# Attention values one slot behind the turning of the probabilities, and the low parts of the MLP weights on VectorE

## The chip, the core and the metric

The kernel runs on one core of one Trainium2 chip. The time is the device time of one execution in microseconds, the median of three runs. The engines are TensorE (PE; its weight loads are PEld), VectorE (DVE), ScalarE (ACT), GpSimd (POOL) and SyncE (SP), which here issues the loads of the weights.

## The reference

Two transformer blocks follow each other on 512 tokens of width 1024, in float32. The first has a gated linear recurrence and a sliding-window attention, a squared-ReLU MLP of width 4096 and a gated per-layer input. The second block has two layers. The mixer of layer 0 (`mixer_ab`) has eight heads of a dilated mixture and eight latent heads (low-rank q and kv, RMS-normalised, then expanded); the mixer of layer 1 (`mixer_c`) has eight differential heads. Behind each mixer come a layer norm, a convolutional ffn of width 2816, a second layer norm and a gated per-layer input.

```python
def dense_attention(q, k, v, scale):
    ...
        s = jnp.einsum("bhqd,bhkd->bhqk", qi, kf) * scale
        return jnp.einsum("bhqk,bhkd->bhqd", jax.nn.softmax(s, axis=-1), vf)
...
def diff_attention(q, k, v, lam):
    ...
        s = jnp.einsum("bhcqd,bhckd->bhcqk", qi, kf) * (dh ** -0.5)
        a = jax.nn.softmax(s, axis=-1)
        return jnp.einsum("bhqk,bhkd->bhqd", a[:, :, 0] - lam * a[:, :, 1], vf)
...
def conv_ffn(x, w_gate, w_up, conv_w, conv_b, w_down):
    ...
    return (jax.nn.gelu(c) * u) @ w_down
...
    cq = rms_norm(h[..., o3:o4], q_norm, RMS_EPS)
    ckv = rms_norm(h[..., o4:o5], kv_norm, RMS_EPS)
...
            hm = _rmsnorm(x, g_mlp[l])
            x = x + jnp.square(jax.nn.relu(hm @ w_up[l])) @ w_down[l]
```

## The kernel before

Float32 precision is made from three matmuls: every operand is split into a rounded high part and the low rest, and a product adds high by high (L1192), low by high (L1193) and high by low (L1194) in a PSUM bank. Activations stay in SBUF. The weights stream through 360 chunks of eight 128x128 tiles: SP loads a chunk into one of three raw slots (`RAW_SLOTS`), ACT writes its high part (`w_hi`, L1335) into one of four split slots (`SPLIT_SLOTS`), and POOL subtracts to get its low part (`w_lo`, L1850). The low part frees the raw slot for the load three chunks on.

The program is written out by a planner in Python (`make_plan`) as one list of steps, and each engine takes its own steps from that list in that order. What an engine does is thus fixed before the run; between engines there are only semaphores. `Plan.bank` hands out PSUM banks of a range, and the step that next writes a bank waits for the event named as its last reader. `Plan.later(n, fn)` puts a step n weight products further on. `weave` mixes several generators into one order in proportion to their numbers of steps; a third number in a stream is the share of the stretch at which that stream begins.

The stages that matter here, by start in the trace: MLP of block 1 (560 to 960 us), `mixer_ab` (1000 to 1368), layer norm and ffn of layer 0 (1368 to 1750), `mixer_c` (1815 to 2110), layer norm and ffn of layer 1 (2110 to 2490).

Both mixers are loops over slots, a head (unit) each. In one slot three units are woven: the projections of one unit (weight products, rotation, splits), the softmax of an earlier one (scores on PE, L1715 maxima, exponentials on ACT L1451, probabilities L1724 or L1729 on DVE), and the value product of a still earlier one. The value product first has to turn the probabilities, four times: PE transposes a 128x512 tile in four matmuls into bank 5 or 6 (L1198, the *turn*), ACT rounds the high part from the bank (`pt_hi`, L1360), DVE subtracts the low part (`pt_lo`, L1538; the fourth tile is held in `a_hi`, `a_lo` or `h_hi`, `h_lo`), and then come the products with the values (`v_hi`, `v_lo`), *pv* 0 to 3, into bank 7. Before the change `times_values` yields the four turns and then the four pv of one unit in the same slot. `head_values` and `diff_values_split` transpose v of a head into a bank (a *turn_v*) and split it. `norm_latents` makes the root mean squares of the two latents (sums on PE, L1236) and is chained ahead of the first latent head. In the layer norms DVE centers a tile (L1762), scales it (L1774) and takes the low part (L1780) that PE waits for.

```python
    def times_values(unit, units, probs, vv, first, last, room, bank_free):
...
        for ct in range(8):
            if ct < 4:
...
    def later(self, products, fn):
        self.due.append([products, fn])
...
        key = slot_after[x]
        return key is None or (key[1] < c if key[0] == "w_used" else events.chunk_at[key] < c)
```

The last line decides where, in the order of an engine, chunk x is split: as soon as, by the list, the chunk that had its split slot before has been used, which is at the first product of chunk x-3.

## Time and profile before

| what | value |
|---|---|
| median of 3 runs | 2542.35 us (2542.28 to 2543.19) |
| the profiled execution's own time | 2548.16 us |
| its span | 2546.8 us |
| mean granted TensorE clock | 0.974 |
| busy PE, DVE, ACT, POOL | 2379.2, 1104.6, 1056.7, 1097.2 us |

The span runs from the first to the last instruction of the profiled execution; 1.36 us of its time lie around it. The busy times are sums over the whole program. A page of the profile shows them by engine, and the trace can be asked for any stretch: which engine was busy, what a group of instructions took, and what ended an engine's idle time.

### The profile page before, as it was taken

What the parts mean: (1) busy time and instruction counts of PE and PEld (TensorE: products, weight loads), DVE (VectorE), ACT (ScalarE), POOL (GpSimd) and SP (SyncE); (2) the same over time, 40 slices, a digit from 0 to 9 for tenths busy, and PEclk for the clock granted to TensorE, in tenths of its full rate; (3) what the DMA queues carried; (4) which work ended last, traced back from release to release, by engine and by line L of the source; (5) the groups of instructions that cost most, each with busy time, mean ns of one, the idle gap of its engine ahead of it and who ended that gap; (6) DMA issues with size and microseconds to landing.
All of it is one profiled execution on the core that took longest, in us unless ns stands there. A gap on an engine that the chain in (4) does not pass through costs nothing.

```text
span 2546.8 us, 27255 instructions
## 1 busy us (share of the span) xinstructions
PE 2379.2 (93%) x10316; PEld 1871.8 (73%) x10316; DVE 1104.6 (43%) x1898; ACT 1056.7 (41%) x1687; POOL 1097.2 (43%) x543
## 2 busy tenths in 40 slices
PE   5889998999999998997889999999899999999998
PEld 3657776888888886665667888887666667888886
DVE  4567365332231234555655323125466655222235
ACT  4444267433332343444444423235355554323234
POOL 5332344564444455322234434444544444444462
...
GB/s 134 42 34 50 83 75 74 101 99 108 91 96 107 96 94 75 34 49 39 25 39 63 108 87 108 99 100 79 76 52 50 50 58 84 107 92 99 91 101 65
DMA packets 56722, 198.29 MB, mean 78 GB/s; under 512 B 6417, under 2 KB 6929, under 8 KB 56593
## 3 DMA queue, kind: packets, MB, share of 16 engines
...
q8 instruction: 83, 1.36, 0.2%
q14 instruction: 47, 0.38, 0.0%
...
## 4 chain that ended last, share of the span: by engine, by line
PE 62%; DVE 19%; ACT 11%; issue 4%; POOL 3%; DMA 0%; DVEq 0%; ACTq 0%; POOLq 0%
PE bank L1192 20%; PE bank L1194 19%; PE bank L1193 19%; DVE stats_sb L1715 2%; POOL w_lo L1850 2%; ACT w_hi L1335 2%; PE bank L1198 2%; DVE t_tiles L1724 1%; DVE pt_lo L1538 1%; DVE t_tiles L1704 1%; ACT t_tiles L1385 1%; ACT pt_hi L1360 1%; POOL m_tiles L1891 1%; ACT x_resid L1484 1%; DVE x_resid L1774 1%
## 5 line engine op out<-in xcount | busy, mean ns | idle before, releaser
L1850 POOL TENSOR_TENSOR w_lo<-w_raw,w_hi 128x1024 fp32r<-128x1024 f32 x359 | 862.6, 2406 | 1116.8 <-ACT w_hi L1335 1061.7
L1192 PE MATMUL bank<-a_hi,w_hi 128*128 128x512 f32 x1512 | 619.3, 410 | 30.2 <-POOL a_lo L1878 13.2
L1193 PE MATMUL bank<-a_lo,w_hi 128*128 128x512 f32 x1512 | 598.6, 396 | 0.0
L1194 PE MATMUL bank<-a_hi,w_lo 128*128 128x512 f32 x1512 | 598.4, 396 | 0.0
L1192 PE MATMUL bank<-h_hi,w_hi 128*128 128x512 f32 x1296 | 517.6, 399 | 15.1 <-ACT w_hi L1335 5.5
L1194 PE MATMUL bank<-h_hi,w_lo 128*128 128x512 f32 x1296 | 506.5, 391 | 0.0
L1193 PE MATMUL bank<-h_lo,w_hi 128*128 128x512 f32 x1296 | 506.5, 391 | 0.0
L1335 ACT ACTIVATE w_hi<-w_raw 128x1024 fp32r<-128x1024 f32 x339 | 354.9, 1050 | 324.5 <-PE bank L1194 308.8
L1192 PEld LDWEIGHTS bank<-a_hi,w_hi 128*128 128x128 f32 x1512 | 290.0, 192 | 107.0 <-issue 35.3
L1194 PEld LDWEIGHTS bank<-a_hi,w_lo 128*128 128x128 f32 x1512 | 289.4, 191 | 62.5
L1193 PEld LDWEIGHTS bank<-a_lo,w_hi 128*128 128x128 f32 x1512 | 290.3, 192 | 59.1 <-issue 3.9
L1192 PEld LDWEIGHTS bank<-h_hi,w_hi 128*128 128x128 f32 x1296 | 244.3, 188 | 76.7 <-issue 17.8
L1193 PEld LDWEIGHTS bank<-h_lo,w_hi 128*128 128x128 f32 x1296 | 244.6, 189 | 52.4 <-issue 3.8
L1194 PEld LDWEIGHTS bank<-h_hi,w_lo 128*128 128x128 f32 x1296 | 244.4, 189 | 51.6
L1693 DVE SCALAR_TENSOR_TENSOR x_resid<-x_resid,bank 128x512 f32<-128x512 f32 x104 | 71.1, 685 | 342.7 <-PE bank L1194 342.7
L1538 DVE TENSOR_TENSOR pt_lo<-bank,pt_hi 128x512 fp32r<-128x512 f32 x100 | 69.0, 691 | 123.2 <-ACT pt_hi L1360 114.1
L1198 PE MATMUL bank<-mats,t_tiles 128*128 128x128 f32 x496 | 81.6, 290 | 33.4 <-DVE t_tiles L1724 17.7
L1787 DVE SCALAR_TENSOR_TENSOR t_tiles<-bank,vec,t_tiles 128x511 f32<-128x511 f32 x44 | 33.0, 749 | 177.6 <-ACT t_tiles L1489 177.6
L1198 PEld LDWEIGHTS bank<-mats,t_tiles 128*128 128x128 f32 x496 | 63.6, 149 | 60.8 <-DVE t_tiles L1724 22.3
L1360 ACT ACTIVATE h_hi<-t_tiles 128x512 fp32r<-128x512 f32 x54 | 34.1, 632 | 135.7 <-DVE t_tiles L1793 40.2
L1489 ACT ACTIVATE t_tiles<-bank,vec 128x512 f32<-128x512 f32 x44 | 34.2, 778 | 116.8 <-PE bank L1194 116.8
L1793 DVE TENSOR_TENSOR t_tiles<-t_tiles,bank 128x512 f32<-128x512 f32 x44 | 30.2, 687 | 118.8 <-PE bank L1194 115.0
...
## 6 DMA issues: line engine op xcount, KB each, us to landing
w_raw<-in_weights SPq DMA_DIRECT2D x359, 512.0 KB, 3.5
...
```

The costliest lines, as they stand in the source:

```text
L1192: pe.matmul(out, w_parts[0], x_parts[0], start=start, stop=False)
L1193: pe.matmul(out, w_parts[0], x_parts[1], start=False, stop=False)
L1194: return pe.matmul(out, w_parts[1], x_parts[0], start=False, stop=stop)
L1198: done = pe.transpose(out[:, i * P:(i + 1) * P], tile, ident)
L1335: act.activation(hi, raw[:, x % RAW_SLOTS, :], ACT.Copy).then_inc(*up("w_rounded_act", "w_hi", x))
L1360: act.activation(pair(s.buf)[0][rows], ap(s.tmp)[rows], ACT.Copy).then_inc(*up("act_rounded", "hi", op, i))
L1489: act.activation(ap(s.buf), bank, ACT.Identity, bias=col("ffn_conv_b", layer * FT2 + ft), scale=col("ffn_conv_w", (layer * 3 + 1) * FT2 + ...
L1538: dve.tensor_tensor(lo[rows], ap(s.tmp)[rows], f32(hi[rows]), ALU.subtract).then_inc(*up("dve_rest", "lo", op, i))
L1693: dve.scalar_tensor_tensor(x_sb[:, n, :], x_sb[:, n, :], s.arg, bank, ALU.mult, ALU.add).then_inc(*up("dve_value", "x", stage, n))
L1715: dve.tensor_reduce(st[:, 0:1], bank, AX.X, ALU.max, negate=True).then_inc(*up("dve_value", "nmax", *s.key))
L1787: dve.scalar_tensor_tensor(y[:, 1:S], bank[:, 0:S - 1], taps[0], y[:, 1:S], ALU.mult, ALU.add).then_inc(*up("dve_value", "ffn_left", layer ...
L1850: pool.tensor_tensor(lo, raw[:, x % RAW_SLOTS, :], f32(hi), ALU.subtract).then_inc(*up("w_rest", "w_lo", x))
```

## The change

There are four parts.

1. In the MLP of block 1 and in both ffn's `w_lo` is written by DVE, with one subtraction of 128x1024 per chunk (196 chunks); POOL keeps the other 163. A step `rest_by` in the list switches this.
2. For the latent heads and the differential heads, the four pv of a unit stand one slot behind its turns, and mix with the turns of the next unit as pv, pv, turn, pv, turn, pv, turn, turn. The output is split, or copied out, directly behind pv 3. Both mixers have one slot more, and `turn_v` comes later.
3. `norm_latents` becomes `first_latent`: the squares of kv come first, then the splits and the root of q, and the root of kv goes between the first head's q products and kv products.
4. For the eight units of the dilated mixture the order turns, then pv stays, but starts at 0.12 of the slot rather than at 0.05.

```diff
@@ -605,6 +605,7 @@
     ple_tile, ple_square, ple_finish = rms_norm("ple", h, lambda k: ("x", "down3", k), (("tile", "w_ple_gate0", 7),),
                                                 (("ple_in", 0, 7),))
     n_grp = D_FF1 // D
+    p.add("rest_by", arg="dve")
...
@@ -678,23 +680,32 @@
         waiting()
         yield
 
-    def times_values(unit, units, probs, vv, first, last, room, bank_free):
-
-        moved = []
-        for ct in range(8):
-            if ct < 4:
-                key = (unit, ct)
-                b, before = p.bank(5, 7, ("lo", "pt", key))
-                p.add("turn", unit, ct, n=ct, bank=b, buf=tuple(probs), before_bank=before, before=units)
-                dst = room[ct]
-                p.split("pt", key, dst, ("bank", b), (("turned", unit, ct),), (("pv", unit, ct),), lo="dve")
-                moved.append(dst)
-            else:
-                c = ct - 4
-                before = p.this_bank(7, *bank_free) if c == 0 and first else ()
-                p.add("pv", unit, c, n=c, buf=moved[c], tmp=vv, before_bank=before, first=first and c == 0,
-                      last=last and c == 3)
+    def turn_probs(unit, units, probs, room):
+
+        for ct in range(4):
+            b, before = p.bank(5, 7, ("lo", "pt", (unit, ct)))
+            p.add("turn", unit, ct, n=ct, bank=b, buf=tuple(probs), before_bank=before, before=units)
+            p.split("pt", (unit, ct), room[ct], ("bank", b), (("turned", unit, ct),), (("pv", unit, ct),), lo="dve")
             yield
+
+    def times_values(unit, vv, first, last, room, bank_free, use):
+
+        for c in range(4):
+            before = p.this_bank(7, *bank_free) if c == 0 and first else ()
+            p.add("pv", unit, c, n=c, buf=room[c], tmp=vv, before_bank=before, first=first and c == 0, last=last and c == 3)
+            if c == 3:
+                use()
+            yield
+
+    def in_turn(pvs, turns):
+
+        for stream in (pvs, pvs, turns, pvs, turns, pvs, turns, turns):
+            if stream is not None:
+                next(stream, None)
+                yield
+        for stream in (pvs, turns):
+            if stream is not None:
+                yield from stream
 
     def qkv_of(prefix, n, op, src, dst, dst_free, values, s0, s1):
         banks = {}
...
 
+    def mixture_room(i):
+        return [*pt, h[7] if i < 8 else a[6]]
+
+    def mixture_turns(i):
+        return turn_probs(i, (("probs", i, 3),), t[4 * (i % 2):4 * (i % 2) + 4], mixture_room(i))
+
     def mixture_values(i):
-        yield from times_values(i, (("probs", i, 3),), t[4 * (i % 2):4 * (i % 2) + 4], i % 2, i % 2 == 0, i % 2 == 1,
-                                [*pt, h[7] if i < 8 else a[6]], out_free(i))
-        if i % 2:
-            p.split("ab_att", i // 2, h[i // 2], ("bank", 7), (("pv", i, 3),), (("tile", "ab_w_out", 7),), lo="dve")
+        def split_pair():
+            if i % 2:
+                p.split("ab_att", i // 2, h[i // 2], ("bank", 7), (("pv", i, 3),), (("tile", "ab_w_out", 7),), lo="dve")
+
+        return times_values(i, i % 2, i % 2 == 0, i % 2 == 1, mixture_room(i), out_free(i), split_pair)
 
     q_mom = Moment("q_lat", [("rstd", 0)])
     kv_mom = Moment("kv_lat", [m[7]])
@@ -756,26 +774,28 @@
 
     lat_free = lambda i: (("tile", "ab_q_up", 7),) if i < QL else (("tile", "ab_kv_up", 7),)
 
-    def norm_latents():
+    def first_latent():
+
+
         kpe = QL + KVL
-        p.add("rotate_kpe", buf=m[kpe], tmp=m[6], before=(("latent", kpe),), before_tmp=p.take(m[6], ("kpe_rot",)))
+        for i in range(QL, QL + KVL):
+            gain_latent(kv_mom, i, ("kv_norm", i - QL))
         for i in range(QL):
             p.split("lat", i, a[i], m[i], (("gain_latent", i),), lat_free(i), lo="pool" if i % 2 else "dve")
         yield
+        q_mom.root(p.bank(0, 2, ("rstd", "q_lat")), 1.0 / Q_LORA, RMS_EPS, frees=(("q_up_in", 7),), over=B_DIM, step=m[6])
+        yield
+        p.add("rotate_kpe", buf=m[kpe], tmp=m[6], before=(("latent", kpe),), before_tmp=p.take(m[6], ("kpe_rot",)))
         for i in range(QL, QL + KVL):
-            gain_latent(kv_mom, i, ("kv_norm", i - QL))
             p.split("lat", i, a[i], m[i], (("gain_latent", i),), lat_free(i), lo="pool" if i % 2 else "dve")
-            yield
         p.split("lat", kpe, a[kpe], m[kpe], (("kpe_rot",),), (("kpe_copied", 1, 1),), lo="dve", rows=slice(B_NOPE, B_DIM))
         p.free[m[kpe]] = (("hi", "lat", kpe), ("lo", "lat", kpe))
         yield
-        yield
-        q_mom.root(p.bank(0, 2, ("rstd", "q_lat")), 1.0 / Q_LORA, RMS_EPS, frees=(("q_up_in", 7),), over=B_DIM, step=m[6])
+        p.add("root_table", before=(("rstd", "q_lat"), ("kpe_rot",)))
+        head = qkv_latent(0)
+        yield from some_of(head, QL)
         kv_mom.root(p.bank(0, 2, ("rstd", "kv_lat")), 1.0 / KV_LORA, RMS_EPS, frees=(("kv_up_in", 7),), step=m[6])
-        yield
-        yield
-        p.add("root_table", before=(("rstd", "q_lat"), ("kpe_rot",)))
-        yield
+        yield from head
 
     def qkv_latent(hh):
 
@@ -825,38 +845,43 @@
         elif slot < n_a + 1 + B_HEADS:
             part, steps = qkv_latent(slot - n_a - 1), 2 * head_steps
             if slot == n_a + 1:
-                part, steps = chained(norm_latents(), part), 3 * head_steps + 1
+                part, steps = first_latent(), 2 * head_steps + 4
         elif slot == n_a + 1 + B_HEADS:
...
-        soft, vals = slot - 2, slot - 3
+            part, steps = chained(some_of(steps_1, (KT - 1) * ahead_1 - KT), some_of(steps_2, 2 * ahead_2)), 12
+        else:
+            part, steps = some_of(steps_2, (KT - 3) * ahead_2), (KT - 3) * ahead_2
+        soft, turns, vals = slot - 2, slot - 3, slot - 4
         softmax = None if not 0 <= soft < n_ab else mixture_softmax(soft) if soft < n_a else latent_softmax(soft - n_a)
-        values = None if not 0 <= vals < n_ab else mixture_values(vals)
-        weave((part, steps), (softmax, 4), (values, 12 if slot == n_ab + 2 else 8, 0.05))
+        if 0 <= turns < n_a:
+            values = chained(mixture_turns(turns), mixture_values(turns))
+        else:
+            values = in_turn(mixture_values(vals) if n_a <= vals < n_ab else None, mixture_turns(turns) if 0 <= turns < n_ab else None)
+        weave((part, steps), (softmax, 4), (values, 8, 0.12 if turns < n_a else 0.05))
...
-        if n_a < slot <= n_a + B_HEADS:
-            j = slot - n_a - 1
-            p.later(1, lambda j=j: head_values(("ab", 8 + j), m[2 + j % 2], (("kv_up_in", j),), [(j % 2, slice(HD, P))],
-                                               lambda k: values_of(8 + j)))
+            values_ab(7)
+        if n_a + 2 <= slot < n_ab + 2:
+            j = slot - n_a - 2
+            p.later(2, lambda j=j: head_values(("ab", 8 + j), m[2 + j % 2], (("kv_up_in", j),), [(j % 2, slice(HD, P))],
+                                               lambda k: values_of(8 + j), (5, 7) if j == B_HEADS - 1 else (0, 2)))
@@ -1000,7 +1027,7 @@
         yield from qkv_of("c_", hh, "c", h, qk[2 * (hh % 2):2 * (hh % 2) + 2], (("scores", ("c", hh, 1), 3),), m[2], m[3], lambda: ("rstd", 0))
 
     def diff_values_split(hh):
-        b, before = p.bank(0, 2, ("lo", "c_vals", hh))
...
@@ -1034,13 +1061,11 @@
         waiting()
         yield
 
+    def diff_turns(hh):
+        return turn_probs(("c", hh), (("probs", ("c", hh, 1), 3),), t[4 * (hh % 2):4 * (hh % 2) + 4], [*pt, a[7]])
+
     def diff_values(hh):
-        unit = ("c", hh)
-        yield from times_values(unit, (("probs", ("c", hh, 1), 3),), t[4 * (hh % 2):4 * (hh % 2) + 4], hh % 2, True, True, [*pt, a[7]],
-                                (("diff_out", hh),))
-        p.add("diff_out", hh, n=hh, buf=m[4], before=p.take(m[4]))
         mom = Moment(("sub", hh), [m[5]])
-        mom.square(m[4], (("diff_out", hh),), None)
 
         def norm():
             mom.root(p.bank(5, 7, ("log", mom.norm)), 1.0 / P, LN_EPS, frees=(("sub_scaled", hh),))
+        def take_out():
+            p.add("diff_out", hh, n=hh, buf=m[4], before=p.take(m[4]))
+            mom.square(m[4], (("diff_out", hh),), None)
+            p.later(2, norm)
+
+        return times_values(("c", hh), hh % 2, True, True, [*pt, a[7]], (("diff_out", hh),), take_out)
+
+    for slot in range(C_HEADS + 3):
         if slot < C_HEADS:
             part, steps = qkv_diff(slot), 3 * KT
         elif slot == C_HEADS:
             p.flush()
             load_p(2, m[0:2])
+            p.later(6, lambda: diff_values_split(C_HEADS - 1))
             jobs_1, steps_1 = outputs_ahead("c_w_out", "c_att", a, "mix1", 0, ahead_1, 0, 2)
             part, steps = some_of(steps_1, KT), KT
-        else:
+        elif slot == C_HEADS + 1:
...
-              (diff_values(slot - 2) if 0 <= slot - 2 < C_HEADS else None, 14 if slot == C_HEADS + 1 else 9))
-        if slot < C_HEADS:
-            p.later(2, lambda hh=slot: diff_values_split(hh))
+              (diff_softmax(soft) if 0 <= soft < C_HEADS else None, 5),
+              (in_turn(diff_values(vals) if 0 <= vals < C_HEADS else None, diff_turns(turns) if 0 <= turns < C_HEADS else None), 8, 0.03))
+        if slot < C_HEADS - 1:
+            p.later(20, lambda hh=slot: diff_values_split(hh))
@@ -1517,6 +1553,10 @@
                         q.wait_ge(slot_after[x])
                     q.wait_ge(("load_w", x))
                     dve.tensor_copy(hi, raw[:, x % RAW_SLOTS, :]).then_inc(*up("w_rounded_dve", "w_hi", x))
+                if rester.get(x, "pool") == "dve":
+                    hi, lo = slot(slot_of[x])
+                    q.wait_ge(("load_w", x), ("w_hi", x))
+                    dve.tensor_tensor(lo, raw[:, x % RAW_SLOTS, :], f32(hi), ALU.subtract).then_inc(*up("w_rest_dve", "w_lo", x))
                 chunk[0] += 1
 
         n_mm = 0
@@ -1851,7 +1891,8 @@
 
         def rest_until(c):
             while chunk_free(chunk[0], c):
-                rest(chunk[0])
+                if rester.get(chunk[0], "pool") == "pool":
+                    rest(chunk[0])
                 chunk[0] += 1
 
         pool.memset(small[:, 0:1], RMS_EPS).then_inc(*up("pool_value", "eps", RMS_EPS))```

The number of matmuls does not change. Three places show what moves.

PE, a slot of the latent heads, `mixer_ab`: bank 7 collects the pv, banks 5 and 6 take the turns, `qk_hi` are the scores of another unit. Before, pv 2 and pv 3 of one unit, with the fourth turn of that same unit five products ahead of pv 3:

```order
L1192 MATMUL bank7<-pt_hi,v_hi 128x512
L1193 MATMUL bank7<-pt_lo,v_hi 128x512
L1194 MATMUL bank7<-pt_hi,v_lo 128x512
L1192 MATMUL bank4<-qk_hi 128x512
L1193 MATMUL bank4<-qk_lo,qk_hi 128x512
L1194 MATMUL bank4<-qk_hi,qk_lo 128x512
L1192 MATMUL bank7<-a_hi,v_hi 128x512
L1193 MATMUL bank7<-a_lo,v_hi 128x512
L1194 MATMUL bank7<-a_hi,v_lo 128x512
```

After, the same pv 2 and pv 3, which belong to the unit whose turns were done a slot earlier:

```order
L1228 MATMUL bank7<-pt_hi,v_lo 128x512
L1232 MATMUL bank5<-mats,t_tiles 128x128 x4
L1226 MATMUL bank3<-qk_hi 128x512
L1227 MATMUL bank3<-qk_lo,qk_hi 128x512
L1228 MATMUL bank3<-qk_hi,qk_lo 128x512
L1226 MATMUL bank7<-a_hi,v_hi 128x512
L1227 MATMUL bank7<-a_lo,v_hi 128x512
L1228 MATMUL bank7<-a_hi,v_lo 128x512
L1232 MATMUL bank6<-mats,t_tiles 128x128 x4
L1226 MATMUL bank4<-qk_hi 128x512
L1227 MATMUL bank4<-qk_lo,qk_hi 128x512
L1228 MATMUL bank4<-qk_hi,qk_lo 128x512
```

The turns 1 and 2 of the next unit have moved to both sides of pv 3, and pv 3 no longer stands a few products behind the turn that feeds it.

PE, a slot of `mixer_c`, around the turn_v of a head (`m_tiles`). Before:

```order
L1198 MATMUL bank6<-mats,t_tiles 128x128 x4
L1192 MATMUL bank0<-h_hi,w_hi 128x512
L1193 MATMUL bank0<-h_lo,w_hi 128x512
L1194 MATMUL bank0<-h_hi,w_lo 128x512
L1236 MATMUL bank5<-m_tiles,mats 128x512
L1198 MATMUL bank1<-mats,m_tiles 128x128 x4
L1294 MATMUL bank3<-qk_hi 128x512
```

After:

```order
L1232 MATMUL bank1<-mats,m_tiles 128x128 x4
L1226 MATMUL bank0<-h_hi,w_hi 128x512
L1227 MATMUL bank0<-h_lo,w_hi 128x512
L1228 MATMUL bank0<-h_hi,w_lo 128x512
L1232 MATMUL bank6<-mats,t_tiles 128x128 x4
L1226 MATMUL bank0<-h_hi,w_hi 128x512
L1227 MATMUL bank0<-h_lo,w_hi 128x512
L1228 MATMUL bank0<-h_hi,w_lo 128x512
L1226 MATMUL bank1<-h_hi,w_hi 128x512
```

The turn_v moved to the end of its slot; two products and a turn behind it, the next head's first product writes the same bank 1.

DVE, the layer norm ahead of the ffn of layer 0. Before:

```order
L1768 TENSOR_TENSOR t_tiles<-t_tiles 128x512
L1770 SCALAR_TENSOR_TENSOR t_tiles<-bank,t_tiles 128x512
L1762 SCALAR_TENSOR_TENSOR x_resid<-bank,x_resid 128x512 x3
L1774 SCALAR_TENSOR_TENSOR x_resid<-x_resid,vec,bank 128x512 x2
L1780 SCALAR_TENSOR_TENSOR a_lo<-x_resid,vec,a_hi 128x512
```

After:

```order
L1808 TENSOR_TENSOR t_tiles<-t_tiles 128x512
L1810 SCALAR_TENSOR_TENSOR t_tiles<-bank,t_tiles 128x512
L1802 SCALAR_TENSOR_TENSOR x_resid<-bank,x_resid 128x512 x3
L1559 TENSOR_TENSOR w_lo<-w_raw,w_hi 128x1024
L1814 SCALAR_TENSOR_TENSOR x_resid<-x_resid,vec,bank 128x512 x2
L1820 SCALAR_TENSOR_TENSOR a_lo<-x_resid,vec,a_hi 128x512
```

The low part of a chunk of gate weights, L1559, now stands between the centering and the scaling of the first tiles.

## Rows read from the trace of the kernel before

**Rows 1.** The page: busy time of PE, and the group of POOL's low parts.

```profile
PE 2379.2 (93%) x10316; PEld 1871.8 (73%) x10316; DVE 1104.6 (43%) x1898; ACT 1056.7 (41%) x1687; POOL 1097.2 (43%) x543
...
L1850 POOL TENSOR_TENSOR w_lo<-w_raw,w_hi 128x1024 fp32r<-128x1024 f32 x359 | 862.6, 2406 | 1116.8 <-ACT w_hi L1335 1061.7
```

**Rows 2.** Busy us of each engine (and instructions) by window, then granted clock, DMA.

```profile
600.00:650.00 50.00, 50.00 (x222) 41.39 (x221) 8.33 (x12) 13.24 (x15) 24.73 (x11) 1.00 0.36 113
900.00:950.00 50.00, 50.00 (x218) 40.71 (x217) 15.82 (x17) 22.18 (x31) 33.47 (x16) 1.00 0.38 115
...
1150.00:1200.00 50.00, 36.55 (x139) 24.94 (x137) 28.88 (x53) 21.90 (x41) 14.26 (x8) 0.83 0.13 42
1200.00:1250.00 50.00, 40.45 (x177) 31.37 (x177) 32.42 (x63) 24.02 (x51) 12.52 (x9) 0.88 0.07 21
1250.00:1300.00 50.00, 40.34 (x188) 32.02 (x189) 34.55 (x66) 22.83 (x50) 12.42 (x8) 0.92 0.09 27
...
1950.00:2000.00 50.00, 45.31 (x216) 31.91 (x216) 31.12 (x55) 27.61 (x55) 21.02 (x13) 1.00 0.15 43
```

**Rows 3.** DVE groups, 560 to 960 and 1400 to 1740: busy, mean ns, idle before.

```profile
L1538 DVE TENSOR_TENSOR a_lo<-t_tiles,a_hi 128x512 fp32r<-128x512 f32 x32 | 24.5, 766 | 47.7 <-ACT a_hi L1360 47.7
...
L1538 DVE TENSOR_TENSOR h_lo<-t_tiles,h_hi 128x512 fp32r<-128x512 f32 x22 | 19.2, 871 | 17.3 <-ACT h_hi L1360 17.3
...
L1821 DVE TENSOR_TENSOR t_tiles<-t_tiles,m_tiles 128x512 f32<-128x512 f32 x1 | 0.7, 691 | 0.0
```

**Rows 4.** Waits of PE, 1160 to 1320: total us, times, longest.

```profile
PE bank L1192 <- DVE a_lo L1538: 11.1, 6, 2.6
PE bank L1198 <- DVE t_tiles L1724: 9.4, 7, 3.2
PE bank L1236 <- DVE m_tiles L1546: 8.7, 1, 8.7
```

**Rows 5.** Timeline in the latent slots: start, us, engine, instruction [idle before, releaser].

```profile
1246.87 0.47 PE L1192 MATMUL bank<-a_hi,v_hi 128*128 128x512 f32 x1 [2.63 <-DVE a_lo L1538]
...
1260.67 0.58 ACT L1360 ACTIVATE a_hi<-bank 128x512 fp32r<-128x512 f32 x1
...
1261.35 0.69 DVE L1538 TENSOR_TENSOR a_lo<-bank,a_hi 128x512 fp32r<-128x512 f32 x1 [2.19 <-ACT a_hi L1360]
...
1262.19 0.47 PE L1192 MATMUL bank<-a_hi,v_hi 128*128 128x512 f32 x1 [1.85 <-DVE a_lo L1538]
```

**Rows 6.** Waits of PE in the dilated mixture, 1000 to 1160.

```profile
PE bank L1198 <- DVE t_tiles L1724: 9.1, 4, 4.1
```

**Rows 7.** Waits of PE in the differential heads, 1840 to 2040.

```profile
PE bank L1198 <- DVE t_tiles L1729: 8.7, 6, 2.3
PE bank L1240 <- ACT m_tiles L1455: 5.3, 5, 1.1
```

**Rows 8.** Timeline of PE: the first turn of two neighbouring differential slots.

```profile
1951.30 0.66 PE L1198 MATMUL bank<-mats,t_tiles 128*128 128x128 f32 x4 [1.27 <-DVE t_tiles L1729]
...
1982.54 0.66 PE L1198 MATMUL bank<-mats,t_tiles 128*128 128x128 f32 x4 [1.28 <-DVE t_tiles L1729]
```

**Rows 9.** Timelines of DVE, ACT, POOL and PE at the layer norm and ffn start.

```profile
1374.48 1.40 DVE L1774 SCALAR_TENSOR_TENSOR x_resid<-x_resid,vec,bank 128x512 f32<-128x512 f32 x2
1376.01 2.51 DVE L1780 SCALAR_TENSOR_TENSOR a_lo<-x_resid,vec,a_hi 128x512 fp32r<-128x512 f32 x1
...
1379.70 0.74 DVE L1780 SCALAR_TENSOR_TENSOR a_lo<-x_resid,vec,a_hi 128x512 fp32r<-128x512 f32 x1
...
1374.10 1.05 ACT L1335 ACTIVATE w_hi<-w_raw 128x1024 fp32r<-128x1024 f32 x1
...
1375.59 2.38 POOL L1850 TENSOR_TENSOR w_lo<-w_raw,w_hi 128x1024 fp32r<-128x1024 f32 x1 [9.00 <-ACT w_hi L1335]
1395.53 7.02 POOL L1850 TENSOR_TENSOR w_lo<-w_raw,w_hi 128x1024 fp32r<-128x1024 f32 x3 [17.56 <-ACT w_hi L1335]
...
1397.98 0.60 PE L1192 MATMUL bank<-a_hi,w_hi 128*128 128x512 f32 x1 [2.71 <-ACT w_hi L1335]
```

50 lines of the change are left out of this document (26 added, 24 removed).

## The prediction

> **What bounds the kernel now.** I began with the page. PE is busy for 2379.2 us, 93% of the span, and POOL's largest group is the low parts of the weights: 359 of them, 2.406 us each [rows 1]. So the kernel is bound by PE, and at most the 7% in which PE idles, and the time in which its clock is low, can be won without taking matmuls away, of which the change takes none. Next come windows, to see where the idle time lies. In the MLP PE is busy 50.00 of 50 us at granted clock 1.00, with 218 to 222 matmuls [rows 2]: nothing can be won there. In the latent stage it is busy only 36.55, 40.45 and 40.34 of 50 us, at clocks 0.83, 0.88 and 0.92; in the differential stage 45.31 of 50 at clock 1.00 [rows 2]. Then the waits of PE by what ended them. In the latent stage 11.1 us in six waits are pv 3 waiting for the low part of the fourth turned tile, 9.4 us in seven are the first turn waiting for probabilities, and 8.7 us is one wait for the sum of squares of the latents [rows 4]. In the dilated mixture 9.1 us go to turns that wait for probabilities [rows 6]; in the differential heads 8.7 us to turns and 5.3 us to the rotation [rows 7].
>
> **Latent slots.** Two neighbouring pv 3 start at 1246.87 and 1262.19, so a slot lasts 15.32 us [rows 5]. 100 us hold 6.53 slots; PE is busy 80.79 of them and DVE 66.97 [rows 2], which is 12.4 and 10.3 us per slot, PE's at a clock near 0.9. So neither fills the slot: PE waits for a chain. The chain is visible at 1260.67: ACT's high part 0.58, DVE's low part 0.69, then pv 3, which had waited 1.85 us [rows 5]; with work ahead of it on both queues, five products are not enough cover. One slot behind, pv 3 finds its tile made long before, so the six waits, 11.1 us, go. The first turn now stands behind two pv, 2 x 0.70 us of PE work (estimated from a product in the timeline: three matmuls at the rate of 222 in 50 us are 0.68 us), which covers most of the mean wait of (9.4 - 3.2) / 6 = 1.03 us; the 3.2 is the first unit, counted below. That is 17.3 us at most. What is late next: in a slot of 13 us DVE would be busy 10.3 / 13 = 79%, with maxima, probabilities, splits and rotations in one order, so that turns will wait for their bank's split, or scores for POOL's low part of q. The trace of before doesn't show that; the bounds are nothing returned and all returned. I take a quarter, 4.3 us: -13.
>
> **First latent head.** The 8.7 us is the sum over the latents waiting for DVE, and the 3.2 us the first turn behind it [rows 4]. With the squares of kv first, and the root of kv between the first head's q and kv products, other products stand where PE stood still; but the same DVE work must pass before the first head's scores. Bounds: 0 and -11.9. I take -5, a little under half, since DVE is already busy 28.88 of 50 us there [rows 2].
>
> **Clock.** At the clocks granted from 1150 to 1300, PE's busy time holds 36.55 x 0.17 + 40.45 x 0.12 + 40.34 x 0.08 = 14.3 us lost to the lower level, 1.2 in place of 2.4 GHz; in the MLP, where PE never idles, the clock is 1.00 [rows 2]. The stage keeps idle time, so I give back 4; bounds 0 and -14.3.
>
> **Dilated mixture.** Turns start at 0.12 of the slot, not 0.05, so probabilities have longer to arrive, but the pv behind are compressed. Of 9.1 us [rows 6] I take back 2; bounds +2 and -9.1.
>
> **Differential slots.** A slot lasts 1982.54 - 1951.30 = 31.24 us [rows 8], and its named waits are 14.0 us in six slots, 2.33 each [rows 7]. Both lose their cause: turns come behind two pv, and turn_v, which the rotation's operand was queued with on ACT, moves. But the order shows a new wait: turn_v writes bank 1, and two products and one turn later the next head's first product writes bank 1 again. Its cover is about 2 x 0.68 + 0.5 = 1.9 us; the chain is the transposition, ACT's high part and DVE's low part, by the tiles of the turns 0.58 + 0.69 [rows 5] and about 0.5 for the transposition, with queues of engines that are 62% and 55% busy (31.12 and 27.61 of 50 [rows 2]). I take 1.1 us of wait there, and 0.5 for a turn that must wait for a bank which the root of the previous head's norm holds. So 2.33 - 1.6 = 0.7 us per slot; seven slots: -5. Bounds: nothing returned, -16, and more returned than won, +5. The additional slot of each mixer costs no matmul; it thins out the tail, which has the out products to fill it.
>
> **Low parts by DVE.** A chunk is 24 matmuls: 50 / 222 x 24 = 5.41 us, so 9.25 chunks in 50 us. A subtraction of two SBUF tiles of 128x512 takes 0.691 us on DVE when alone [rows 3]; for 128x1024 I estimate 1.3, with POOL's 2.406 [rows 1] as the upper bound. The busiest MLP window then has DVE at 15.82 + 9.25 x 1.3 = 27.8 us, or 38.1 at the upper bound, of 50: it stays hidden, as POOL's was, and 196 of them cost nothing while they stay under (50 - 15.82) / 9.25 = 3.7 us. They show only where PE waits for them, at the entrances to the two ffn's. In the first [rows 9] the new subtraction must wait for ACT's high part, which ends at 1375.15, so that the scaling behind it, now at 1374.48, starts at about 1376.45: 2.0 late. In exchange the low part of the normed tile, 2.51 us beside POOL's 2.38, should take the 0.74 of its neighbours: 1.8 back, so +0.2. Twenty us later PE waits 2.71 us for a low part that POOL begins at 1395.53 and ends some 2.34 later (7.02 / 3); DVE would be done 1.1 earlier. Two ffn's: 2 x (0.2 - 1.1) = -2; bounds -5 (both waits gone) and +4 (the delay without the exchange).
>
> The Trainium skill speaks against this part: its page PSUM — Partial Sum Buffer (section Engine vs sequencer instructions) says that VectorE's queue is strictly first in, first out. By that rule the scaling can't pass the waiting subtraction, and the +0.2 stands; if it could, the term would be 2 x (-1.8 - 1.1) = -6. No row of before has such a wait at that place. Its page Perfetto Trace Analysis (section Optimizing Scalar/DVE Operations) warns that GpSimd and DVE share a read port, so that moving work between those two might not help; by that the term would be 0.
>
> **Sum.** -13 - 5 - 4 - 2 - 5 - 2 = -31. The profiled execution took 2548.16 us, 1.36 of it around the span, and becomes 2517.2; the median is 5.8 lower than the profiled execution, which gives 2511.4.
>
> **Rivals.**
> Waits re-form (22%). The waits of PE come from DVE's order, and a pv moved away only uncovers the next entry. For it: DVE's 10.3 us in a slot. Against: 15.32 is far from that. Latent slots -5, clock 0, mixture 0, differential 0, first head -5, entrances -2: -12, 2530.
>
> All cover holds (13%). Latent slots -17, first head -9, clock -9, mixture -4, differential -10, entrances -3: -52, 2490. For it: PE needs only 12.4 us per latent slot even at the low clock. Against: that leaves nothing for the splits' queues.
>
> Slower: DVE holds evacuations in the MLP (5%). The new subtraction waits in DVE's queue for ACT's high part, and the evacuation of a finished bank stands behind it, so PE waits for a bank. From 31 / 196 = 0.16 us per chunk the change loses; at 0.3 it is 59 - 31 = +28, 2570. Against: the low part is due three chunks, 16 us, later, and DVE idles more than half of each window.
>
> No difference (5%): the slots keep their length because loads or ACT, 24.02 of 50 us busy, set it; 2542 within 5 us. Little speaks for it.
>
> **Numbers.** Forecast 55%, its own range 2500 to 2522. Below 0.2%, 5 us, a measurement can't tell a change. The first two rivals are faster too, less 2% at the edge of the first: faster 0.88, same 0.06, slower 0.06. The range reaches over the first rival and to the middle of the second: 2488 to 2537.
>
> **What would show it.** Latent slots of about 13 us, without a wait of pv 3 on its low part; a clock above 0.9 from 1150 to 1300; the sum's 8.7 us wait broken up; differential slots near 30.5 us, with a new wait of weight products on the low part of v; DVE's low parts near 1.3 us and MLP windows still at 50.00. It would be wrong if MLP windows show PE idle, if DVE's low parts take over 3.7 us, or if latent slots stay at 15.

## The result and the profile after

The changed kernel takes 2530.6 us, median of four runs (2527.85 to 2532.06), against 2542.35 before (a median of four as well): ratio 0.995, interval 0.9938 to 0.9962. It is faster by 11.8 us, where 31 were forecast. The profiled execution took 2531.96 us, its span 2530.7.

The page first: busy us (share) and instructions by engine, and the group of the low parts on VectorE.

```profile
PE 2376.7 (94%) x10316; PEld 1866.8 (74%) x10316; DVE 1322.0 (52%) x2094; ACT 1052.2 (42%) x1687; POOL 625.5 (25%) x347
...
L1559 DVE TENSOR_TENSOR w_lo<-w_raw,w_hi 128x1024 fp32r<-128x1024 f32 x196 | 243.6, 1245 | 240.9 <-ACT w_hi L1371 240.9
```

PE does the same 10316 matmuls [rows 1]. The low part takes DVE 1.245 us, where POOL took 2.406 [rows 1]; 1.3 was the estimate. Windows of after, busy us (and instructions) by engine, then clock, DMA:

```profile
600.00:650.00 50.00, 50.00 (x223) 41.39 (x222) 20.47 (x23) 14.07 (x16) 0.00 (x0) 1.00 0.37 116
...
1150.00:1200.00 50.00, 35.82 (x140) 23.93 (x138) 38.54 (x64) 25.96 (x51) 12.76 (x8) 0.83 0.06 21
1200.00:1250.00 50.00, 42.68 (x199) 33.47 (x198) 34.86 (x68) 25.02 (x56) 13.07 (x9) 0.93 0.08 22
1250.00:1300.00 50.00, 42.96 (x201) 33.84 (x201) 32.28 (x69) 23.95 (x54) 12.20 (x8) 0.93 0.12 35
...
1950.00:2000.00 50.00, 46.12 (x211) 31.72 (x211) 34.71 (x59) 26.20 (x54) 23.14 (x13) 1.00 0.18 53
```

Against [rows 2]: the MLP window is as full as it was, with POOL at 0; of the latent windows two are a little fuller, and the first is not (35.82 against 36.55) and still stands at clock 0.83; the differential window is hardly fuller.

Windows at the same clock time don't hold the same work, since all later stages are shifted. So I lined both timelines up by weight products: the n-th product of a weight tile is the same step in both. The table gives the start of the first product of some chunks in PE's timeline, the difference to before, and what the stretch since the line above contributed (both worked out from the starts).

| chunk | what ends there | before, us | after, us | difference | stretch |
|---|---|---|---|---|---|
| 60 | part without a change | 507.4 | 505.3 | -2.1 | -2.1 |
| 144 | MLP of block 1 | 968.8 | 967.4 | -1.4 | +0.7 |
| 160 | dilated mixture | 1152.1 | 1135.8 | -16.3 | -14.9 |
| 176 | latent heads and out products | 1378.7 | 1356.2 | -22.5 | -6.2 |
| 180 | entrance to the first ffn | 1405.1 | 1379.9 | -25.2 | -2.7 |
| 248 | ffn and per-layer input | 1785.7 | 1758.9 | -26.8 | -1.6 |
| 284 | differential heads and out products | 2120.8 | 2107.3 | -13.5 | +13.3 |
| 288 | entrance to the second ffn | 2145.6 | 2131.1 | -14.5 | -1.0 |
| 356 | second ffn | 2526.2 | 2510.0 | -16.2 | -1.7 |

The -2.1 lies ahead of the change: profiled executions differ there by up to 5 us, whatever the kernel. The profiled execution of before also lies 5.8 us above its median, that of after 1.4, so the table ends at -16.2 where the medians differ by 11.8. The rest is a result for each stage, good to some 2 or 3 us. One stage, the mixture, gives more than the whole change measured; the differential stage takes nearly as much away. The -1.6 and -1.7 of the two ffn's are not the change's: with its low parts alone these stretches take 380.4 and 380.6 us, as before (380.6 and 380.5).

### The profile page after: what moved, and what is told of

Read it like the earlier page. It is cut to its first block, busy times and chain, and to the rows that moved or that the text cites. A ratio compares the mean times of both kernels' runs of the same rounds, so it can differ in the third digit from the quotient of the medians.

```text
span 2530.7 us, 27249 instructions
## 1 busy us (share of the span) xinstructions
PE 2376.7 (94%) x10316; PEld 1866.8 (74%) x10316; DVE 1322.0 (52%) x2094; ACT 1052.2 (42%) x1687; POOL 625.5 (25%) x347
## 4 chain that ended last, share of the span: by engine, by line
PE 65%; DVE 17%; ACT 11%; issue 4%; POOL 3%; DMA 0%; DVEq 0%; ACTq 0%; POOLq 0%
PE bank L1226 21%; PE bank L1227 20%; PE bank L1228 20%; DVE stats_sb L1755 2%; POOL w_lo L1890 2%; ACT w_hi L1371 2%; DVE pt_lo L1578 1%; DVE t_tiles L1744 1%; DVE t_tiles L1764 1%; PE bank L1232 1%; ACT t_tiles L1421 1%; ACT pt_hi L1396 1%; POOL m_tiles L1932 1%; DVE t_tiles L1634 1%; PE bank L1276 1%
## 5 line engine op out<-in xcount | busy, mean ns | idle before, releaser
L1226 PE MATMUL bank<-a_hi,w_hi 128*128 128x512 f32 x1512 | 617.8, 409 | 45.9 <-POOL a_lo L1919 17.4
L1227 PE MATMUL bank<-a_lo,w_hi 128*128 128x512 f32 x1512 | 596.5, 395 | 0.0
L1228 PE MATMUL bank<-a_hi,w_lo 128*128 128x512 f32 x1512 | 596.5, 395 | 0.0
L1226 PE MATMUL bank<-h_hi,w_hi 128*128 128x512 f32 x1296 | 520.7, 402 | 20.7 <-DVE v_lo L1578 5.8
L1890 POOL TENSOR_TENSOR w_lo<-w_raw,w_hi 128x1024 fp32r<-128x1024 f32 x163 | 392.6, 2413 | 539.1 <-ACT w_hi L1371 484.0
L1228 PE MATMUL bank<-h_hi,w_lo 128*128 128x512 f32 x1296 | 508.6, 392 | 0.0
L1227 PE MATMUL bank<-h_lo,w_hi 128*128 128x512 f32 x1296 | 508.5, 392 | 0.0
L1371 ACT ACTIVATE w_hi<-w_raw 128x1024 fp32r<-128x1024 f32 x339 | 355.2, 1051 | 320.5 <-PE bank L1228 303.1
L1226 PEld LDWEIGHTS bank<-a_hi,w_hi 128*128 128x128 f32 x1512 | 288.8, 191 | 124.9 <-issue 38.2
L1559 DVE TENSOR_TENSOR w_lo<-w_raw,w_hi 128x1024 fp32r<-128x1024 f32 x196 | 243.6, 1245 | 240.9 <-ACT w_hi L1371 240.9
L1228 PEld LDWEIGHTS bank<-a_hi,w_lo 128*128 128x128 f32 x1512 | 288.1, 191 | 62.3
L1227 PEld LDWEIGHTS bank<-a_lo,w_hi 128*128 128x128 f32 x1512 | 289.0, 191 | 58.9 <-issue 4.1
L1226 PEld LDWEIGHTS bank<-h_hi,w_hi 128*128 128x128 f32 x1296 | 245.4, 189 | 88.0 <-issue 29.4
L1228 PEld LDWEIGHTS bank<-h_hi,w_lo 128*128 128x128 f32 x1296 | 245.6, 190 | 52.3
L1227 PEld LDWEIGHTS bank<-h_lo,w_hi 128*128 128x128 f32 x1296 | 246.1, 190 | 50.6 <-issue 2.4
L1941 POOL TENSOR_TENSOR t_tiles<-x_resid 128x512 f32<-128x512 f32 x4 | 5.2, 1292 | 722.2 <-DVE x_resid L1733 722.2
L1919 POOL TENSOR_TENSOR h_lo<-t_tiles,h_hi 128x512 fp32r<-128x512 f32 x24 | 32.1, 1337 | 376.7 <-PE bank L1228 320.0
L1578 DVE TENSOR_TENSOR pt_lo<-bank,pt_hi 128x512 fp32r<-128x512 f32 x100 | 68.5, 689 | 107.3 <-ACT pt_hi L1396 94.3
L1232 PEld LDWEIGHTS bank<-mats,t_tiles 128*128 128x128 f32 x496 | 61.7, 145 | 42.7 <-DVE pt_lo L1578 10.5
L1232 PE MATMUL bank<-mats,t_tiles 128*128 128x128 f32 x496 | 78.6, 282 | 14.9 <-DVE pt_lo L1578 5.5
```

The source lines that it names most:

```text
L1226: pe.matmul(out, w_parts[0], x_parts[0], start=start, stop=False)
L1227: pe.matmul(out, w_parts[0], x_parts[1], start=False, stop=False)
L1228: return pe.matmul(out, w_parts[1], x_parts[0], start=False, stop=stop)
L1232: done = pe.transpose(out[:, i * P:(i + 1) * P], tile, ident)
L1371: act.activation(hi, raw[:, x % RAW_SLOTS, :], ACT.Copy).then_inc(*up("w_rounded_act", "w_hi", x))
L1559: dve.tensor_tensor(lo, raw[:, x % RAW_SLOTS, :], f32(hi), ALU.subtract).then_inc(*up("w_rest_dve", "w_lo", x))
```

## The experiments

All ran in alternation with the kernel before. Ratios are to its runs beside them.

**The low parts alone.** Before, plus part 1 of the change.

```diff
+    p.add("rest_by", arg="dve")
...
+                if rester.get(x, "pool") == "dve":
...
+                    dve.tensor_tensor(lo, raw[:, x % RAW_SLOTS, :], f32(hi), ALU.subtract).then_inc(*up("w_rest_dve", "w_lo", x))
```

> The kernel before, with only the low parts of the MLP and ffn weights moved to VectorE. Theory S (each stage keeps its own sum; the differential stage ate the gain): 2 to 4 us faster than before, all at the entrances and ends of the MLP stages, MLP windows still 50.00 of 50. Rival H (VectorE holds something up in the MLP and the loss lies there): no faster or slower than before.

2541.0 us, ratio 0.9996, interval 0.9988 to 1.0005. No difference can be told at that resolution, which excludes both a gain over 3 us and a loss over 1.3.

**All but the differential part.** The changed kernel, with the loop of `mixer_c` of before.

```diff
-              (in_turn(diff_values(vals) if 0 <= vals < C_HEADS else None, diff_turns(turns) if 0 <= turns < C_HEADS else None), 8, 0.03))
+              (diff_values(slot - 2) if 0 <= slot - 2 < C_HEADS else None, 14 if slot == C_HEADS + 1 else 9))
...
-            p.later(20, lambda hh=slot: diff_values_split(hh))
+            p.later(2, lambda hh=slot: diff_values_split(hh))
```

> The changed kernel with the differential heads put back into the order of before (turns and values in one slot, turn_v two products into the next slot). Theory S: some 11 us faster than the changed kernel, about 2518 to 2521. Rival N (the loss seen in the differential stage is one profiled execution's clock, not the order): within 3 us of the changed kernel, 2528 to 2533.

2524.89 us, ratio 0.9928 (0.9916 to 0.9941), 5.7 us faster than the changed kernel, where 11 were expected.

**The differential part alone**, the reverse exchange on the kernel before.

> The kernel before with only the differential heads in the new order. Theory S: 8 to 13 us slower than before, 2550 to 2555. Rival N: within 3 us of before. The forecast as it stood: 5 us faster.

2552.48 us, ratio 1.0044 (1.0031 to 1.0057): 10.6 slower than the runs beside it (2541.92). The differential part loses by itself. The two runs put its cost at 5.7 and 10.6 us, and their intervals overlap; by starts of products, chunks 252 to 284, it costs 8.7 us in the changed kernel (325.8 against 317.1) and 9.6 in the kernel before (322.9 against 313.3).

**The mixture's later start alone.** One number of part 4:

```diff
-        weave((part, steps), (softmax, 4), (values, 12 if slot == n_ab + 2 else 8, 0.05))
+        weave((part, steps), (softmax, 4), (values, 12 if slot == n_ab + 2 else 8, 0.12 if vals < n_a else 0.05))
```

> The kernel before with only the dilated mixture's value stream beginning at 0.12 of its slot rather than at 0.05. Theory S, by the aligned traces: about 12 us faster, 2529 to 2532. The forecast as it stood: 2 us faster. Rival L (the gain there comes from elsewhere, as the aligned position of products shifts between the mixture and the latents): 0 to 4 us.

2528.15 us, ratio 0.9946 (0.9933 to 0.996): 13.8 faster, so more than the whole change brings. The waits of turns for probabilities, 9.1 us before [rows 6], are now:

```profile
PE bank L1198 <- DVE t_tiles L1724: 2.9, 2, 2.1
```

The same stretch of weight products (chunks 144 to 156) in before, in after and with this alone:

```profile
968.80:1122.40 153.60, 137.39 (x544) 95.34 (x544) 76.39 (x150) 62.92 (x116) 55.87 (x31) 0.92 0.17 54
```

```profile
967.40:1107.90 140.50, 129.21 (x545) 90.88 (x545) 74.68 (x150) 61.24 (x116) 56.47 (x31) 0.98 0.19 59
```

```profile
964.20:1105.40 141.20, 128.69 (x545) 90.38 (x545) 74.65 (x150) 61.34 (x116) 56.50 (x31) 0.98 0.19 58
```

PE's idle time falls from 153.60 - 137.39 = 16.2 us to 11.3 in after and 12.5 here. The time lost to the clock falls from 137.39 x 0.08 = 11.0 to 129.21 x 0.02 = 2.6 in after. There the stretch is 13.1 us shorter: some 5 from the waits and 8 from the clock; here it is 12.4 us shorter. What the clock gives back varies. The run below with later starts in place of the lag has the same order in the mixture, and the stretch is 10.5 us shorter there, with idle time down to 9.9:

```profile
964.30:1107.40 143.10, 133.22 (x545) 94.14 (x545) 74.70 (x150) 61.70 (x116) 56.45 (x31) 0.94 0.18 58
```

**Turn of v earlier.** The changed kernel; the transposed v comes two products earlier.

```diff
-            p.later(20, lambda hh=slot: diff_values_split(hh))
+            p.later(18, lambda hh=slot: diff_values_split(hh))
```

> The changed kernel, with the turn of v of a differential head two weight products earlier (18 instead of 20 into the next head), so that five products and two turns rather than two products and a turn stand between it and the next writer of its bank. Theory V (the 1.28 us wait per slot on the low part of v took the place of the removed waits): that wait goes in seven slots, 6 to 9 us faster than the changed kernel, 2522 to 2525. Rival Q (the slot is set by the engines' queues, a wait taken away comes back a few products on): 0 to 2 us faster.

2531.38 us, ratio 0.9952 (0.9937 to 0.9967), like the changed kernel. First the waits of PE in the changed kernel's differential slots (1813 to 2022: total us, times, longest), then in the same slots of this run (1818 to 2027):

```profile
PE bank L1226 <- DVE v_lo L1578: 5.8, 5, 1.3
PE bank L1232 <- ACT m_tiles L1404: 3.0, 5, 0.6
PE bank L1330 <- ACT t_tiles L1487: 2.8, 2, 2.2
PE bank L1232 <- DVE rstd_sb L1614: 2.4, 2, 2.0
```

```profile
PE bank L1232 <- DVE rstd_sb L1614: 16.0, 7, 3.3
PE bank L1330 <- ACT t_tiles L1487: 2.8, 2, 2.2
```

The two waits, 1.28 and 0.60 us in a slot, went, and one came, five times of some 1.9 us and twice of 3.3: the turn of v waits for its bank, which the rotation (DVE reads the bank into `rstd_sb`, L1614) has just used. My theory that the waits on `v_lo` cost what they show has fallen: the wait moved along the chain.

**The same, a later norm, and the last low part on VectorE.**

```diff
-                p.split("c_att", hh, a[hh], m[4], (("sub_scaled", hh),), (("tile", "c_w_out", 7),))
+                p.split("c_att", hh, a[hh], m[4], (("sub_scaled", hh),), (("tile", "c_w_out", 7),),
+                        lo="dve" if hh == C_HEADS - 1 else "pool")
...
-            p.later(2, norm)
+            p.later(8 if hh < C_HEADS - 2 else 2, norm)
```

> As the run with the earlier turn of v, and in addition the root of a head's norm six products later for the first six heads (behind the fourth turn, so that no turn waits for its bank), and the low part of the last head's output by VectorE rather than GpSimd. Theory V: the 0.60 us per slot and some of the 4.6 us of waits on GpSimd in the tail go too: 4 to 7 us faster than with the earlier turn alone. Rival Q: 0 to 2 us.

2538.51 us, ratio 0.998 (0.9971 to 0.9988): slower than with the earlier turn alone, where both theories had it faster. The turn of v now waits longer, 20.3 us in seven times (16.0 with the earlier turn alone); one of them:

```profile
1957.25 0.66 PE L1233 MATMUL bank<-mats,m_tiles 128*128 128x128 f32 x4 [2.71 <-DVE rstd_sb L1615]
```

The last long wait of the tail is 2.25 us rather than 2.92. The run changes two things at once, and why the later norm costs more was not followed up.

**The latent v in the turns' banks**, on all but the differential part.

```diff
-                                               lambda k: values_of(8 + j), (5, 7) if j == B_HEADS - 1 else (0, 2)))
+                                               lambda k: values_of(8 + j), (5, 7)))
```

> The changed kernel without the differential part (as in the run of all but differential, 2524.9), with the transposed v of every latent head in the banks of the turns (5 and 6) rather than the banks of the projections (0 and 1). Theory V: the waits of weight products on the low part of v in the latent slots, 8.0 us in five, go, and the slots shorten: 4 to 8 us faster, 2517 to 2521. Rival Q: the turns wait for these banks instead, 0 to 2 us or slower.

2522.47 us, ratio 0.9922 (0.9909 to 0.9935), beside 0.9928 without: the intervals overlap. The waits on `v_lo` are gone but for 0.66 us, and turns wait up to 2.62 us for `pt_lo` instead. Another bank moved the wait and won nothing that can be told.

**The old norm of the latents**, on all but the differential part: the old `norm_latents` chained ahead of the first head.

```diff
-                part, steps = first_latent(), 2 * head_steps + 4
+                part, steps = chained(norm_latents(), part), 3 * head_steps + 1
```

> The changed kernel without the differential part, and with the norm of the latents as before (a chain ahead of the first latent head). The forecast as it stood: 5 us slower than with the new one, 2530. Theory M (the long wait only moved from the sums, 8.7 us, to the gain of q, 7.7 us): within 2 us, 2523 to 2527.

2525.8 us, ratio 0.993 (0.9918 to 0.9943), beside 0.9928: the 5 us that were forecast for the new order of the first head are not there, and no difference can be told. With the old norm, and then in the changed kernel, PE's longest waits there:

```profile
PE bank L1304 <- DVE m_tiles L1618: 5.8, 1, 5.8
PE bank L1258 <- POOL qk_lo L1951: 3.8, 1, 3.8
```

```profile
PE bank L1226 <- DVE m_tiles L1788: 7.7, 1, 7.7
PE bank L1226 <- DVE h_lo L1578: 2.7, 1, 2.7
PE bank L1232 <- DVE pt_lo L1578: 2.5, 1, 2.5
```

**Later starts in place of the lag.** On the kernel before, 0.12 for all units of `mixer_ab`:

```diff
+        weave((part, steps), (softmax, 4), (values, 12 if slot == n_ab + 2 else 8, 0.05 if slot == n_ab + 2 else 0.12))
```

> The kernel before with the value stream of all units, mixture and latent, beginning at 0.12 of the slot; nothing moved a slot. Theory O (a later start gives the same cover as a slot of lag): latent turns stop waiting for probabilities, so 3 to 6 us faster than the mixture's offset alone (2528.2), 2522 to 2525, as good as the changed kernel without its differential part (2524.9). Rival P (pv 3 then waits longer for its low part): 2528 to 2533.

2523.47 us, ratio 0.9922 (0.9908 to 0.9935): as good as the changed kernel without its differential part (0.9928). By products the two agree as well: chunks 160 to 176 take 220.5 us in both, and 223.3 with the mixture's offset alone. Waits of PE in the latent slots of this run:

```profile
PE bank L1192 <- DVE a_lo L1538: 8.6, 6, 1.4
PE bank L1198 <- DVE pt_lo L1538: 6.9, 8, 2.6
PE bank L1198 <- DVE t_tiles L1724: 0.5, 1, 0.5
```

Turns no longer wait for probabilities (9.4 us before [rows 4]), but they wait for the low parts behind which their banks come free; here too much of the wait came back. Then on all but the differential part, a start at 0.06 for the differential heads:

```diff
-              (diff_values(slot - 2) if 0 <= slot - 2 < C_HEADS else None, 14 if slot == C_HEADS + 1 else 9))
+              (diff_values(slot - 2) if 0 <= slot - 2 < C_HEADS else None, 14 if slot == C_HEADS + 1 else 9, 0.0 if slot == C_HEADS + 1 else 0.06))
```

> The changed kernel with the differential heads in the order of before (2524.9), but their value stream beginning at 0.06 of the slot. Theory O: the 8.7 us in which turns waited for probabilities shrink by half or more, 4 to 8 us faster, 2517 to 2521. Rival Q (the slot is set elsewhere and the wait comes back at another product): 2523 to 2527.

2503.13 us, ratio 0.9841 (0.9827 to 0.9854): some 22 us faster than with the old start, and far more than either theory gave. A window of 150 us in its differential slots, and all waits of PE from 1830 to 2000:

```profile
1850.00:2000.00 150.00, 149.55 (x699) 107.75 (x697) 114.94 (x204) 86.04 (x176) 72.59 (x43) 1.00 0.19 60
```

```profile
PE bank L1341 <- POOL qk_lo L1930: 0.4, 1, 0.4
PE bank L1243 <- ACT m_tiles L1502: 0.2, 1, 0.2
```

PE is busy in 149.55 of 150 us. Chunks 261 and 264 start at 1867.0 and 1895.5, so a slot lasts 28.5 us, against 31.24 [rows 8]; eight slots make the 22 us. In the order of before PE had turns waiting for probabilities and rotations for ACT's copy [rows 7]; both are gone, and nothing has come in their place. The lagged order with a later start of its stream was not run, so a loss of the lag as such can't be told from a start that is too early.

**More VectorE work.** One additional maximum behind each of the latent heads' 32, on a constant tile:

```diff
+                if s.kind == "scores":
+                    q.wait_ge(("load", "mask", 1))
+                    dve.tensor_reduce(st[:, 2:3], mask[:, 0:S], AX.X, ALU.max).then_inc(*up("dve_value", "extra", *s.key))
```

> The changed kernel with the differential heads in the order of before (2524.9), with one more VectorE instruction, a maximum over 512 columns of a constant tile whose result nobody reads, behind each of the 32 maxima of the latent heads: some 0.6 us each, 19 us of VectorE work. Theory D (VectorE's queue sets the latent slots, which is why the removed waits came back): 14 to 22 us slower. Rival E (chains through several engines set them, VectorE has room): 0 to 8 us slower.

2530.92 us, ratio 0.9946 (0.9934 to 0.9959): 6.0 us slower than 2524.89, which is from an earlier set of runs; by the ratios it is 4.6. The 32 maxima took 21.6 us (19 were estimated):

```profile
L1769 DVE TENSOR_REDUCE stats_sb<-mask 128x1 f32<-128x512 f32 x32 | 21.6, 675 | 0.0
```

> The kernel before (2542.35) with the same 32 additional maxima. Theory D: less slowed than the changed order if the chain to pv 3 set the slot there, 5 to 12 us. Rival E: 0 to 8 us, as much as in the changed order.

2555.61 us, ratio 1.0043 (1.003 to 1.0055): 11.5 us slower than the runs beside it. Theory D fails in the first run, and the second is beyond what rival E gave. By products, chunks 160 to 176 take 229.2 us with the maxima against 220.5 in the changed order, and 236.2 against 226.6 in the order of before: 8.7 and 9.6 us. So either order passes on less than half of the 21.6 us: VectorE has some room, and the latent slots do not run at its rate alone. That the lag gives more cover than the order of before is not shown.

**Two numbers.** Offsets in all three stages and the low parts on VectorE, with no lag and the old norm; then the offsets without the low parts.

> The kernel before with only later starts of the value streams (0.12 of the slot for mixture and latent heads, 0.06 for differential heads) and the low parts of the MLP weights on VectorE; no pv one slot behind, old norm of the latents. Theory O: the lag adds nothing to the offsets, 2500 to 2505, as the changed kernel with the differential offset (2503.1). Rival G (the lag of the latent heads is worth something of its own): 2506 to 2512.

> As the run with offsets and low parts, with the low parts of the MLP weights on GpSimd as before: two numbers differ from the kernel before. Theory O: 0 to 4 us slower than with the low parts on VectorE, 2501 to 2508. Rival W (the low parts on VectorE matter more once the other waits are gone): 6 us slower or more.

2504.75 us, ratio 0.9852 (0.9837 to 0.9867), and 2507.36 us, ratio 0.9861 (0.9844 to 0.9877). They beat the changed kernel by 26 and 23 us, the second with two numbers changed in the kernel before. The intervals overlap, and that of the first overlaps with the 0.9841 of the lagged latent heads: in the time of the whole kernel no worth of the lag can be told, nor of the low parts.

## Why the prediction was wrong

The direction was right, and the sum was 2.6 times too large. By the table, the mixture gave 14.9 us where 2 were forecast; the latent heads with the first head and the clock gave 6.2 where 22 were; the differential heads cost 13.3 where 5 were to be won. That the total still fell into the wide range of 2488 to 2537 was luck: one error paid for the others. By its own steps:

**Latent slots, -13.** This step failed: "I take a quarter, 4.3 us" as returned. The waits that the lag was to remove are gone, but new ones stand in their place. The largest waits of PE in the same stretch of after (chunks 160 to 168; against [rows 4]):

```profile
PE bank L1226 <- DVE v_lo L1622: 8.2, 6, 2.6
PE bank L1226 <- DVE m_tiles L1788: 7.7, 1, 7.7
PE bank L1226 <- DVE h_lo L1578: 4.6, 3, 2.7
PE bank L1232 <- DVE pt_lo L1578: 4.3, 4, 2.5
PE bank L1226 <- POOL qk_lo L1919: 2.5, 1, 2.5
```

They add up to 27.3 us; the three kinds that were to go or shrink had 29.2 [rows 4]. So the slots did not get to 13 us. Two pv 3 six slots apart, before and after (the second pair):

```profile
1231.00 0.47 PE L1192 MATMUL bank<-a_hi,v_hi 128*128 128x512 f32 x1 [1.42 <-DVE a_lo L1538]
1323.59 0.39 PE L1192 MATMUL bank<-a_hi,v_hi 128*128 128x512 f32 x1
```

```profile
1219.07 0.40 PE L1226 MATMUL bank<-a_hi,v_hi 128*128 128x512 f32 x1
1307.39 0.40 PE L1226 MATMUL bank<-a_hi,v_hi 128*128 128x512 f32 x1
```

That is 15.4 us a slot before and 14.7 after, close to the 15 that I had named as a sign of being wrong. By the timelines, lag and new first head together are worth 2.7 us: chunks 160 to 168 take 162.7 us in all but the differential part and 168.9 with the mixture's offset alone, but the out products behind take 57.9 in place of 54.4, as the last unit's pv went there. Executions with this same order differ by 3 us in the stretch (159.5 to 162.7), so the gain is small, and its size is not settled. The rival "waits re-form", at 2530, had the total nearly right, but with its place wrong: it had the mixture at 0.

**First head, -5.** Wrong: the wait of 8.7 us became one of 7.7. The first kv product, at 1170.68, waits for the bank of the first head's q, which DVE scales by its root (L1788) at 1169.94, behind other work that keeps it busy without a pause from 1159.42 on. That the same DVE work must pass stood in the prediction, and it was the whole answer: the run with the old norm shows no difference.

**Clock, -4.** About right for the latent stretch: the clock over chunks 160 to 168 rose from 0.89 to 0.91, 137.31 x 0.11 - 134.06 x 0.09 = 3.0 us. It is one sample: runs with the same latent order had 0.91 to 0.95 there. The term failed elsewhere: it covered 1150 to 1300 only, and the mixture's stretch, at 0.92, gave 8.4 us.

**Mixture, -2.** The mechanism was right, only the size was off, and beyond its bound of -9.1: it measured -13.8 alone. I took little from 9.1 us of waits [rows 6] because I expected the pv to be pressed. They were not: 6.2 of the 9.1 went, and with the offset no wait of a pv shows from 1000 us to the end of the mixture. And the clock, of which the sum had nothing for this stage, came on top.

**Differential slots, -5.** This step failed: +10.6 alone. The new waits came where I put them and as large as I put them, 1.28 on `v_lo` (forecast 1.1) and 0.60 on the bank (0.5). But a slot in after, between the waits of two turns at 1893.89 and 1925.07, lasts 31.18 us, as before. PE idles 31.18 - 29.25 = 1.93 us of it, against 2.34 in the slot of [rows 8]; the two windows, before and after, and the waits:

```profile
1951.30:1982.54 31.24, 28.90 (x134) 20.54 (x134) 21.23 (x38) 16.93 (x35) 13.71 (x8) 1.00 0.17 51
```

```profile
1893.89:1925.07 31.18, 29.25 (x135) 20.27 (x135) 21.55 (x38) 16.57 (x35) 14.03 (x9) 1.00 0.15 51
```

```profile
1893.89 0.66 PE L1232 MATMUL bank<-mats,t_tiles 128*128 128x128 f32 x4 [0.60 <-ACT m_tiles L1404]
1896.52 0.47 PE L1226 MATMUL bank<-h_hi,w_hi 128*128 128x512 f32 x1 [1.27 <-DVE v_lo L1578]
...
1925.07 0.66 PE L1232 MATMUL bank<-mats,t_tiles 128*128 128x128 f32 x4 [0.60 <-ACT m_tiles L1404]
1927.70 0.70 PE L1226 MATMUL bank<-h_hi,w_hi 128*128 128x512 f32 x1 [1.28 <-DVE v_lo L1578]
```

And I wrote that the additional slot costs no matmul and "thins out the tail, which has the out products to fill it". It costs no matmul, but the tail is not filled. By starts of products, chunks 276 to 284 take 64.8 to 66.4 us in the four runs with lagged differential heads and 57.1 to 57.7 in all others. The tail of before, and with the differential part alone:

```profile
2063.70:2120.80 57.10, 53.99 (x234) 41.84 (x232) 25.48 (x36) 26.77 (x39) 33.87 (x18) 1.00 0.21 65
```

```profile
2057.80:2123.70 65.90, 59.16 (x247) 45.05 (x245) 24.64 (x36) 28.49 (x41) 34.75 (x19) 0.97 0.18 56
```

Of these 8.8 us, 2.7 are the four pv of the last head, which now stand there (12 matmuls, at 222 in 50 us), 3.6 are idle time (6.7 in place of 3.1) and some 1.8 the clock (59.16 x 0.03). The slots of chunks 252 to 276, which have these four pv fewer, gave nothing for them: 257.0 us against 256.2. Runs with the order of before lie between 255.8 and 259.6 there, at clocks of 0.97 to 0.99, so more can't be told of the slots. In the tail of after:

```profile
PE bank L1226 <- POOL a_lo L1919: 4.6, 2, 2.9
PE bank L1226 <- DVE h_lo L1820: 2.0, 1, 2.0
PE bank L1226 <- DVE v_lo L1578: 1.3, 1, 1.3
PE bank L1232 <- DVE pt_lo L1578: 1.2, 1, 1.2
```

The 4.6 us are out products waiting for the last heads' normed outputs, which one slot of lag makes late; the tail of before has no such wait. That GpSimd makes this low part is not the cause: with the last one on VectorE the two waits were 1.63 and 2.25 us, and chunks 276 to 284 took 66.0 us.

**Low parts, -2.** Right in mechanism and about right in size at the entrances. DVE at the entrance to the first ffn:

```profile
1352.67 1.22 DVE L1559 TENSOR_TENSOR w_lo<-w_raw,w_hi 128x1024 fp32r<-128x1024 f32 x1 [0.68 <-ACT w_hi L1371]
1353.81 1.40 DVE L1814 SCALAR_TENSOR_TENSOR x_resid<-x_resid,vec,bank 128x512 f32<-128x512 f32 x2
1355.34 0.75 DVE L1820 SCALAR_TENSOR_TENSOR a_lo<-x_resid,vec,a_hi 128x512 fp32r<-128x512 f32 x1
```

The scaling waits behind the low part, which itself waits 0.68 us for ACT, and the normed tile's low part takes 0.75 rather than 2.51 [rows 9]. The rule of the Trainium skill that VectorE's queue is first in, first out (PSUM — Partial Sum Buffer, Engine vs sequencer instructions) agrees with these rows. PE's first wait became 1.95 (1.84 before), the second 1.57 (2.71 before [rows 9]). With the low parts alone the two entrances take 23.7 us each; before they took 26.4 and 24.8, and with the differential part alone, where nothing is changed at the first, that one took 24.9 at a clock of 1.00 rather than 0.94. So some 1.2 us at each entrance is theirs, where 0.9 was forecast, and the rest of the table's -2.7 is the clock. Moving the work from GpSimd to VectorE thus helped a little, against the second doubt in the prediction. One place was overlooked: in the MLP of block 1 (chunks 60 to 144) every run with the low parts on VectorE takes 462.1 or 462.2 us and every other 461.4; at its entrance PE waits 1.26 us in after, rather than 0.48, for a tile of GpSimd's. The MLP windows stayed at 50.00, from 600 to 650 as shown and from 900 to 950 as well, and the low part at 1.245 us is far from the 3.7 at which it would have shown there. The run with this part alone can't tell its 2 us from nothing.
